# Small first loads and the gate maximum's write moved off SyncE's queue in a hybrid mLSTM and pooling decoder layer

## The chip, the cores and the metric

The kernel runs on one Trainium2 chip, on all 8 of its cores at once. The cores share no data: each runs the same program on its own part of the batch. The metric is the device time of the slowest core, in microseconds (us). The time given for a kernel is the median of several runs.

## What is computed

One inference step of one decoder layer, for a prompt of 2048 tokens (each core has one of the 8 sequences) and for 128 single sample tokens with stored state (16 rows a core). Cut to what matters:

```python
mod = silu(c) @ w_ada + b_ada                      # six vectors: sh1, sc1, ga1, sh2, sc2, ga2
hn = rmsnorm(x, g_pre1) * (1 + sc1) + sh1
z = hn @ w_in                                      # q, k, v, o (512 columns each), gates ig and fg, u (512)
# mLSTM, 4 heads of 128, causal, with a running maximum m as stabiliser:
b = cumsum(log_sigmoid(fg + b_fg)); dmat = b_t - b_s + ig_s + b_ig; m = max(b + m0, max_s dmat)
s = (q k^T) * exp(dmat - m);  num = exp(b + m0 - m) * q C0 + s v;  h = num / max(|den|, exp(-m))
h = rmsnorm(h, g_head) * sigmoid(o)
p = (windowed mean of u over 2, 4, 8, 16 tokens - u) @ w_pool * pool_scale
x = x + ga1 * rmsnorm(concat(h, p) @ w_out, g_post1)
hn2 = rmsnorm(x, g_pre2) * (1 + sc2) + sh2
x = x + ga2 * rmsnorm(square(relu(hn2 @ w_up)) @ w_down, g_post2)
```

The final states (C, n, m and the last 15 rows of u) are outputs too.

## The kernel before

One core works on its 2048 prompt rows in NT = 8 tiles of T = 256 tokens (index i; a tile has two halves j of 128). The program is a fixed order of instructions for each of the five instruction streams, written by hand in `tensor_program` (TensorE), `scalar_program` (ScalarE), `vector_program` (VectorE), `gpsimd_program` (GpSimd) and `sync_program` (SyncE). A stream goes on only when the semaphore that its next instruction waits for has come, so an instruction that waits holds up all that stand behind it in its stream. Every DMA is issued by SyncE, in one order.

**The start.** Eight pieces of 1 MB of `w_ada` (`adaA` 0 to 7) land in six staging buffers `stg`. TensorE multiplies them with silu(c) (L518); VectorE adds biases and gains (`mod(1)`, `mod(0)`), TensorE turns the result (L407) and VectorE copies it to `modT`. The first tile's rows x (`load_x(0)`, tile `xn`) are squared on ScalarE (`row_sums(0)`), scaled on VectorE (`scale_rows(0, ...)`, tile `hn`), turned on TensorE (L286), and scaled with `modT` into `hT` (`hT_half`). Between two `adaA` pieces TensorE also turns the pooling weights (`wpT`, L524) and sums the squares of the 16 sample rows (`s_sum(0)`, L431). `s_norm(0)` and `s_hT(0)` then bring the sample rows to the form that `s_proj` (L447) takes.

**The input projection.** Ten pieces of 1 MB of `w_in` follow, two for each of u, v, o, q, k, through the same staging buffers. ScalarE (L727) and VectorE (L1078) each cast half of a piece to bf16; TensorE does the first tile's products block by block as the casts come. A piece is loaded when its buffer's last content has been used.

**The small loads.** `call` (c), `xs` (sample rows), `wp`, `bg` (biases and gains, `bias(1)` and `bias(0)`: 12 DMAs), `gst` (gate columns of `w_in`), `gb`, `pscol`, and later `ghcol`, `sgb` (three times four DMAs), `n0` (four) and `bias(2)` (eight) stand between the large ones in `sync_program`.

**The maximum's bounce.** For each tile the gates (L297) give the running maximum on 4 partitions (tile `MA`; ScalarE's `decay`, L802 and L803, makes the factors beside it). It has to reach all 128 partitions. `bounce(i)` on SyncE writes `MA` to the DRAM scratch `muscr` (L1691), waits until that has landed, and reads it back spread over 128 partitions into `mub` (L1700, two DMAs of 512 KB):

```python
        def bounce(i):
            e.wait_ge(*at("decay", i))
            ...
            e.wait_ge(*at("mus", i))
            ...
                e.dma_start(out=mub[j][:, :, :, :].rearrange("p w h t -> p (w h t)"),
```

`mub` is taken by `weights` on ScalarE (L851, tile `dm`) and by `scaled_q` on GpSimd (L1536, tile `qa`); GpSimd's `mask` (L1503) comes after both, and VectorE's `masked` (L1184, tile `ST`) after that.

**The loop.** Iteration i of the main loop (0 to 6) finishes tile i and projects tile i + 1. SyncE's order in it is: loads of x, an `ada` piece, a store, `bounce(i + 1)`, and behind it a state load `Cb`, another `ada` piece, stores and the next rows x. ScalarE's order is: `forget`, `v_evac`, `head_squares(i, 0)`, `decay(i + 1)`, `state_copy`, `head_scale`, `row_squares`, `out_sums`, `o_evac(i + 1, 0)` and `o_evac(i + 1, 1)` (both L717, tile `sg`), `head_squares(i, 1)`, the copies of q and k, `weights(i + 1, ...)`, the copies of u. In iteration 6 the first pieces of `w_up` come: `up_piece(0, ...)` ahead of the bounce, `up_piece(1, ...)` behind it, and GpSimd casts them (`cast_up`, L1541), `cast_up(1, ...)` ahead of `scaled_q(7, ...)`. Then the MLP's weights are loaded and cast, and TensorE does the MLP of all tiles.

Of the kernel before, what the change touches and what calls it, by code (L numbers as in the profile page):

```python
# [9 lines left out]
ALU = mybir.AluOpType  # L10
# [3 lines left out]
D = 1024  # L14
# [65 lines left out]
def program(nc, st, G):  # L80
# [195 lines left out]
    def tensor_program(e):  # L276
# [235 lines left out]
        for k in range(8):  # L512
# [7 lines left out]
            if k == 6:  # L520
# [5 lines left out]
                s_sum(0)  # L526
# [187 lines left out]
    def scalar_program(e):  # L714
# [182 lines left out]


        e.wait_ge(*at("call"))
# [43 lines left out]
        for i in range(NT - 1):  # L943
# [15 lines left out]
            o_evac(i + 1, 1)  # L959
            head_squares(i, 1)  # L960
# [107 lines left out]
    def vector_program(e):  # L1068
# [75 lines left out]
        def hT_half(u, kk):  # L1144
# [131 lines left out]
        def s_products():  # L1276
            e.wait_ge(*at("read", "z1")); e.wait_ge(*at("s_wa")); e.wait_ge(*at("s_pool"))
# [50 lines left out]
        e.wait_ge(*at("gbf")); e.wait_ge(*at("gbi"))  # L1328
        e.tensor_scalar(out=gb[32:36, :], in0=gb[32:36, :], scalar1=-1.0, scalar2=None, op0=ALU.mult).then_inc(*sig("dve", "gb"))
        e.wait_ge(*at("full", "wpT")); e.wait_ge(*at("pscol"))  # L1330
        e.tensor_tensor(out=wpT[:, :, :], in0=h4(bank("wpT")), in1=pscol[:, :].unsqueeze(2).to_broadcast([128, 4, 128]), op=ALU.mult).then_inc(*sig("dve", "read", "wpT"))
# [4 lines left out]
        s_norm(0)  # L1336
# [3 lines left out]
        s_hT(0)  # L1340
# [141 lines left out]
    def gpsimd_program(e):  # L1482
# [65 lines left out]

        e.memset(call[:, :], 0.0).then_inc(*sig("pool", "call0"))
# [10 lines left out]
        e.memset(gb[:, :], 0.0).then_inc(*sig("pool", "zeros"))  # L1560
        e.memset(gz[:, :], 0.0)
# [17 lines left out]
        e.tensor_copy(out=wg[:, :, 32:36], in_=gst[:, :, 4:8]).then_inc(*sig("pool", "wg"))  # L1579
        const(e.memset(pmask[:, :, :, :], 1.0))  # L1580
# [56 lines left out]
    def sync_program(e):  # L1637
# [14 lines left out]
        def bias(kind):  # L1652
            if kind >= 2:
                e.wait_ge(*at("mod", kind - 2))
# [30 lines left out]
        def bounce(i):  # L1685

            e.wait_ge(*at("decay", i))
            if i >= 2:
                e.wait_ge(*at("mub", i - 2, 0)); e.wait_ge(*at("mub", i - 2, 1))
            for w in range(2):  # L1690
                e.dma_start(out=muscr[i % 2, :, w].rearrange("j h t -> h j t"),  # L1691
                            in_=MA[i % 2][:, w, :].rearrange("h (j t) -> h j t", j=2)).then_inc(*dsig("mus", "mus_", i, w))
            G.found[("mus", i)] = G.found[("mus_", i, 1)]
# [32 lines left out]
        def quads(slot, key, dst, src):  # L1726

            for g in range(4):
                e.dma_start(out=dst(g), in_=src(g)).then_inc(*dsig(slot, key + "_", g))
            G.found[(key,)] = G.found[(key + "_", 3)]  # L1730

# [6 lines left out]
        e.wait_ge(*at("call0"))  # L1738
        e.dma_start(out=call[0:NM, :], in_=c_all[:, :]).then_inc(*dsig("call", "call"))
# [3 lines left out]
        e.wait_ge(*at("zeros"))  # L1743
# [220 lines left out]
```

## Time and profile before

| | us |
|---|---|
| median of 3 runs | 886.82 (886.44 to 888.97) |
| the profiled execution | 887.34 |
| its span, first to last instruction, slowest core (4) | 885.8 |
| spans of the other cores | 871.4 to 883.7 |
| TensorE busy | 772.7 (87%) |
| VectorE, ScalarE, GpSimd busy | 391.3, 363.5, 227.6 |
| DMA, all on one queue | 141.65 MB |

The profile is of one execution. A page gives busy times for each engine and the chain of waits that ended last; the views of the trace give single instructions with their start and duration in us. In brackets behind an instruction stands how long its engine stood idle before it, and what ended that. "SPq" is a DMA issue on SyncE's queue: its duration is that of the issue, not of the transfer.

### The profile page before, as it was taken

Reading aid. Unit: us, or ns where it says so; the run is one execution under the profiler, and the core shown is the slowest. Engines: PE = TensorE matmul, PEld = TensorE weight load, DVE = VectorE, ACT = ScalarE, POOL = GpSimd, SP = SyncE. Lnnn points to the kernel's source line nnn. Section 1 sums busy time; section 2 is a strip of 40 time slices with the busy share of each in tenths; the row PEclk is TensorE's granted clock in tenths of the full one; section 3 lists DMA queues with packets and bytes.
Section 4 is the critical chain, followed back from the end, with each engine's and each line's share of the span. In section 5 each row is a group of like instructions: output and inputs, shape, how many; then the busy total and the mean of one; then the engine's idle time right before and its main releaser. Section 6 shows DMA issues by size and latency. Waiting matters only on the chain.

```text
span 885.8 us, 17784 instructions; the slowest of 8 cores (871.4 to 885.8 us)
## 1 busy us (share of the span) xinstructions
PE 772.7 (87%) x6169; PEld 533.3 (60%) x6212; DVE 391.3 (44%) x717; ACT 363.5 (41%) x777; POOL 227.6 (26%) x204
## 2 busy tenths in 40 slices
PE   2274989889889999846999999999999999999995
PEld 1142564646556566524888887568477585674862
DVE  1041434385544746566851045234353362643611
ACT  2143768567467766523330144233323233141311
POOL 3100430335143453834555240020110110101101
PEclk9568899999899999969999999999999999999998
DMA  8898759734874779974899633002022041120201
GB/s 250 246 307 263 223 189 283 266 89 74 267 267 157 253 248 280 304 237 137 254 294 307 235 118 122 1 24 75 24 85 84 24 132 37 66 79 24 72 1 48
DMA packets 83477, 142.79 MB, mean 161 GB/s; under 512 B 7002, under 2 KB 50718, under 8 KB 82350
## 3 DMA queue, kind: packets, MB, share of 16 engines
q1 hardware_dynamic: 83390, 141.65, 50.3%
q8 instruction: 52, 0.85, 0.4%
q14 instruction: 35, 0.29, 0.2%
HBM read 120.17 MB, written 21.92 MB: 160 GB/s over the span
## 4 chain that ended last, share of the span: by engine, by line
PE 71%; DMA 9%; DVE 8%; issue 5%; ACT 3%; SPq 3%; POOL 1%; DVEq 0%; ACTq 0%; POOLq 0%
PE ps L598 23%; PE ps L698 19%; PE ps L305 7%; PE ps L670 6%; PE ps L368 4%; PE ps L311 3%; DMA muscr<-MA 2%; DMA stg<-w_up 2%; DMA stg<-w_ada 2%; DMA stg<-w_in 1%; PE ps L286 1%; DMA stg<-w_out 1%; PE ps L384 1%; PE ps L421 1%; DVE mixT L1231 1%
## 5 line engine op out<-in xcount | busy, mean ns | idle before, releaser
L698 PE MATMUL ps<-wdn,fT 128*128 128x512 bf16 x750 | 165.6, 379 | 1.1 <-issue 0.2
L717 ACT ACTIVATE rl<-ps 128x512 f32<-128x512 f32 (+1 forms) x136 | 75.1, 553 | 133.1 <-PE ps L598 97.0
L698 PEld LDWEIGHTS ps<-wdn,fT 128*128 128x128 bf16 x768 | 75.1, 98 | 89.2 <-issue 0.2
L598 PE MATMUL ps<-hT,wup 128*128 128x256 bf16 (+1 forms) x1024 | 119.1, 278 | 3.5 <-DVE ST L1184 2.3
L1498 POOL TENSOR_TENSOR stg<-stg,ftmp 128x1024 f32<-128x1024 f32 x15 | 35.7, 2384 | 335.7 <-DVE ftmp L1140 335.7
L1362 DVE TENSOR_TENSOR fT<-rl 128x512 bf16<-128x512 f32 x104 | 85.5, 836 | 67.2 <-ACT rl L717 67.2
L598 PE MATMUL ps<-hTb,wup 128*128 128x256 bf16 x1024 | 113.5, 273 | 0.1
L598 PEld LDWEIGHTS ps<-hT,wup 128*128 128x128 bf16 x1024 | 100.4, 99 | 21.0 <-issue 4.5
L1140 DVE SCALAR_TENSOR_TENSOR ftmp<-ps,stat,GA 128x1024 f32<-128x1024 f32 x31 | 39.7, 1282 | 153.9 <-ACT stat L764 153.9
L598 PEld LDWEIGHTS ps<-hTb,wup 128*128 128x128 bf16 x1024 | 100.0, 98 | 12.6 <-issue 0.2
L305 PE MATMUL ps<-hT,w_in_t 128*128 128x256 bf16 x768 | 91.8, 281 | 10.8 <-ACT w_in_t L727 9.9
L720 ACT ACTIVATE junk<-ps 128x1024 bf16<-128x1024 f32 (+1 forms) x33 | 32.8, 995 | 153.0 <-PE ps L698 121.4
L305 PEld LDWEIGHTS ps<-hT,w_in_t 128*128 128x128 bf16 x768 | 76.0, 101 | 23.4 <-issue 12.8
L1498 POOL TENSOR_TENSOR xq<-xq,ftmp 128x1024 f32<-128x1024 f32 x16 | 39.1, 2442 | 109.3 <-DVE ftmp L1140 105.5
L368 PE MATMUL ps<-w_out_t,mixT 128*128 128x512 bf16 x241 | 61.0, 406 | 6.6 <-DVE modS L1103 1.9
L311 PE MATMUL ps<-w_in_t,hT 128*128 128x512 bf16 x246 | 57.5, 387 | 7.6 <-ACT w_in_t L727 4.3
L670 PE MATMUL ps<-wdn,fT 128*128 128x256 bf16 x512 | 56.2, 273 | 0.0
L670 PEld LDWEIGHTS ps<-wdn,fT 128*128 128x128 bf16 x512 | 50.0, 98 | 5.8
L368 PEld LDWEIGHTS ps<-w_out_t,mixT 128*128 128x128 bf16 x256 | 25.8, 104 | 37.1 <-issue 13.9
L311 PEld LDWEIGHTS ps<-w_in_t,hT 128*128 128x128 bf16 x256 | 24.2, 99 | 38.4 <-issue 12.7
L1161 DVE TENSOR_SCALAR hT<-ps,modT 128x256 bf16<-128x256 bf16 x48 | 16.4, 403 | 58.4 <-PE ps L305 57.3
L1536 POOL TENSOR_TENSOR qa<-qT,mub 128x512 bf16<-128x512 bf16 x16 | 18.4, 1163 | 79.6 <-ACT qT L717 68.3
(249 smaller groups left out, 917.8 us busy)
## 6 DMA issues: line engine op xcount, KB each, us to landing
stg<-w_ada SPq DMA_DIRECT2D x24, 1024.0 KB, 10.6
stg<-w_up SPq DMA_DIRECT2D x16, 1024.0 KB, 8.2
stg<-w_down SPq DMA_DIRECT2D x16, 1024.0 KB, 8.2
stg<-w_in SPq DMA_DIRECT2D x10, 1024.0 KB, 15.5
xn<-x_p SPq DMA_DIRECT2D x16, 512.0 KB, 10.9
mub<-muscr SPq DMA_DIRECT2D x16, 512.0 KB, 6.7
xq<-x_p SPq DMA_DIRECT2D x16, 512.0 KB, 7.2
x1scr<-xq SPq DMA_DIRECT2D x16, 512.0 KB, 4.6
```

Of the source, the lines that this page charges most:

```text
L305: ins = e.matmul(bk[:, h * T:(h + 1) * T], lhsT=w_in_t[:, blk, k, c:c + 128], rhs=hT[:, k, 0:T], start=(k == 0), stop=(k == 7))
L311: ins = e.matmul(bk, lhsT=hT[:, k, j * 128:(j + 1) * 128], rhs=w_in_t[:, blk, k, :], start=(k == 0), stop=(k == 7))
L368: ins = e.matmul(pv[:, half * 512:(half + 1) * 512], lhsT=mixT[i % 2][:, k, j * 128:(j + 1) * 128], rhs=w_out_t[:, k, half * 512:(half + 1 ...
L598: ins = e.matmul(bk[:, h * T:h * T + n], lhsT=wup[(m + h) // 4][:, k, (m + h) % 4 * 128:((m + h) % 4 + 1) * 128], rhs=hTm(t)[:, k, 0:n], s ...
L670: ins = e.matmul(pair("dn", t, j)[:, cb * 256:(cb + 1) * 256], lhsT=fT[t][:, k, j * 128:(j + 1) * 128], rhs=wdn[:, k, cb * 256:(cb + 1) * ...
L698: ins = e.matmul(pv[:, half * 512:(half + 1) * 512], lhsT=fT[0][:, k, j * 128:(j + 1) * 128], rhs=wdn[:, k, half * 512:(half + 1) * 512], ...
L717: e.activation(out=out, in_=src, func=func, **kws_).then_inc(*sig("act", "read", *group))
L720: e.activation(out=out, in_=in_, func=func, **kws_).then_inc(*sig("act", *ev))
L1140: e.scalar_tensor_tensor(out=ftmp[:, j, :], in0=pair(tag, i, j), scalar=stat[:, c:c + 1], in1=GA[:, :], op0=ALU.mult, op1=ALU.mult).then_i ...
L1362: e.tensor_tensor(out=dst[:, m:m + 2, :], in0=r.rearrange("p (a n) -> p a n", a=2), in1=r.rearrange("p (a n) -> p a n", a=2), op=ALU.mult) ...
L1498: e.tensor_tensor(out=x, in0=x, in1=ftmp[:, j, :], op=ALU.add).then_inc(*sig("pool", "res", tag, i, j))
L1536: e.tensor_tensor(out=qa[j][:, :, :], in0=qT[:, :, j * 128:(j + 1) * 128], in1=mub[j][:, 1, :, :], op=ALU.mult).then_inc(*sig("pool", "qa" ...
```

## The change

It changes which stream issues some DMAs and where they stand, and puts the sample rows' norm later.

- ScalarE now issues `call`, `bias(1)`, `bias(0)`, `gst` and both `gb` loads, ahead of `row_sums(0)`. GpSimd issues `xs`, `wp` and `pscol` after its first memsets, and `ghcol`, `sgb` and `n0` after the cast of the gate columns (tile `wg`).
- `bounce` is split. `max_out(i)` (the write to `muscr`) stands in ScalarE's stream: for tile 0 behind `decay(0)`, in the loop behind `o_evac(i + 1, 1)`. `max_in(i)` (wait and read) stays with SyncE, for tile 0 behind the two k pieces instead of ahead of them, in the loop where `bounce` stood.
- `bias(2)` stands behind the four `ada` pieces of kind 2.
- The sample rows' squares, root, sum, norm and turn stand later on ScalarE, VectorE and TensorE; VectorE's waits for `gb` and `wpT` stand behind `scale_rows(0, ...)` and the modulation.
- VectorE's `hT_half` waits for `modT`, and `s_products` for `n0`.

The diff, cut to its core (removed blocks whose new form is shown are left out):

```diff
@@ tensor_program
-                s_sum(0)
                 hT_T(0)
...
-        s_hT(0)
         gates(0)
         win_cast(e, "u")
         fm2("u", 0, 0, 4); fm2("u", 0, 1, 4)
+        s_sum(0)
         win_cast(e, "v")
         tm("v", 0, 0, 2); tm("v", 0, 1, 2)
         gt(0)
+        s_hT(0)
@@ scalar_program
+        def max_out(i):
+            e.wait_ge(*at("decay", i))
+            if i >= 2:
+                e.wait_ge(*at("mub", i - 2, 0)); e.wait_ge(*at("mub", i - 2, 1))
+            for w in range(2):
+                e.dma_start(out=muscr[i % 2, :, w].rearrange("j h t -> h j t"),
+                            in_=MA[i % 2][:, w, :].rearrange("h (j t) -> h j t", j=2)).then_inc(*dsig("mus", "mus_", i, w))
+            G.found[("mus", i)] = G.found[("mus_", i, 1)]
...
+        e.wait_ge(*at("call0"))
+        e.dma_start(out=call[0:NM, :], in_=c_all[:, :]).then_inc(*dsig("call", "call"))
         e.wait_ge(*at("call"))
...
+        bias(1); bias(0)
+        e.dma_start(out=gst[:, :, :], in_=w_in[:, 2048:2056].rearrange("(k p) n -> p k n", p=128)).then_inc(*dsig("gst", "gst"))
+        e.wait_ge(*at("zeros"))
+        e.dma_start(out=gb[0:4, :], in_=b_ig.rearrange("(h o) -> h o", o=1)).then_inc(*dsig("gbi", "gbi"))
+        e.dma_start(out=gb[32:36, :], in_=b_fg.rearrange("(h o) -> h o", o=1)).then_inc(*dsig("gbf", "gbf"))
         row_sums(0)
...
         decay(0)
+        max_out(0)
...
             o_evac(i + 1, 1)
+            max_out(i + 1)
             head_squares(i, 1)
@@ vector_program
-        e.wait_ge(*at("gbf")); e.wait_ge(*at("gbi"))
...
         scale_rows(0, 0); scale_rows(0, 1)
         mod(1)
         mod(0)
         turn(0)
-        s_norm(0)
+        e.wait_ge(*at("gbf")); e.wait_ge(*at("gbi"))
...
         cast_win("v", 1)
+        s_norm(0)
         cast_win("o", 0); cast_win("o", 1)
+        s_hT(0)
@@ gpsimd_program
+        e.wait_ge(*at("zeros"))
+        quads("xs", "xs", lambda g: xs[32 * g:32 * g + NS, :], lambda g: x_s[:, g * 256:(g + 1) * 256])
+        e.dma_start(out=wp[:, :, :], in_=w_pool.rearrange("g c d -> c g d")).then_inc(*dsig("wp", "wp"))
+        e.dma_start(out=pscol[:, :], in_=pool_scale.rearrange("(g c) -> c g", c=128)).then_inc(*dsig("ps", "pscol"))
...
+        e.dma_start(out=ghcol[:, :], in_=g_head.rearrange("(c o) -> c o", o=1)).then_inc(*dsig("gh", "ghcol"))
+        quads("sg", "sgb0", lambda h: sgb[32 * h:32 * h + 32, 0:1], lambda h: b_ig[h:h + 1].partition_broadcast(32))
...
+        quads("sn", "n0", lambda h: n0[32 * h:32 * h + NS, :], lambda h: sn[:, h * 128:(h + 1) * 128])
@@ sync_program
-            if name == "q":
-                bounce(0)
+        max_in(0)
         load_x(2)
...
-        bias(2)
         for p in range(4):
             ada_piece(2, p)
+        bias(2)
         out_piece(0); out_piece(1)
-        bounce(1)
+        max_in(1)
         out_piece(2); out_piece(3)
...
-                bounce(i + 1)
+                max_in(i + 1)
```

SyncE's queue from the last two `adaA` pieces (`stg0`, `stg1` of `w_ada`) to the first `w_in` pieces, before:

```order
L1644 DMA stg0_51<-w_ada 128x2048
L1644 DMA stg1_52<-w_ada 128x2048
L1658 DMA bg_111<-b_ada 32x256
L1660 DMA bg_111<-g_pre1 32x256
...
L1658 DMA bg_111<-b_ada 32x256 x4
L1749 DMA gst_87<-w_in 128x8x8
L1750 DMA gb_90<-b_ig 4x1
L1751 DMA gb_90<-b_fg 4x1
L1752 DMA pscol_93<-pool_scale 128x4x1
L1644 DMA stg2_53<-w_in 128x4x512
```

In the changed kernel nothing stands between `stg1` of `w_ada` and `stg2` of `w_in`. The same queue around the two k pieces (`stg4`, `stg5` of `w_in`), before and then changed:

```order
L1644 DMA stg3_137<-w_in 128x4x512
L1691 DMA muscr<-MA0_81 4x2x128 x2
L1700 DMA mub0_75<-muscr 128x1024
L1700 DMA mub1_76<-muscr 128x1024
L1644 DMA stg4_138<-w_in 128x4x512
L1644 DMA stg5_139<-w_in 128x4x512
L1672 DMA xn_135<-x_p 128x1024 x2
L1763 DMA ghcol_92<-g_head 128x1
```

```order
L1687 DMA stg3_137<-w_in 128x4x512
L1687 DMA stg4_138<-w_in 128x4x512
L1687 DMA stg5_139<-w_in 128x4x512
L1735 DMA mub0_75<-muscr 128x1024
L1735 DMA mub1_76<-muscr 128x1024
L1714 DMA xn_135<-x_p 128x1024 x2
L1687 DMA stg0_51<-w_ada 128x2x1024
```

The write of `MA` has left this queue, and its read stands behind the k pieces. ScalarE's stream in the loop, where the write now stands (`sg` is o's evacuation, `sq` is `head_squares`):

```order
 L717 ACTIVATE sg_56<-ps 128x512
+L912 DMA muscr<-MA1_82 4x2x128 x2
 L859 ACTIVATE sq_130<-ps 128x516
 L863 ACTIVATE Cbf_132<-Cst_131 128x516
```

The write is issued after `sg`, and `sq` stands behind it.

## Rows read from the trace of the kernel before

**Rows 1.** Busy time by stretch, PE, PEld, DVE, ACT, POOL; PEclk, DMA share, GB/s.

```profile
0.00:36.00 36.00, 9.07 (x104) 4.75 (x104) 3.01 (x12) 7.74 (x12) 8.70 (x33) 0.86 0.88 276
36.00:42.00 6.00, 3.20 (x22) 1.93 (x22) 0.00 (x0) 0.47 (x2) 0.24 (x2) 0.50 0.38 69
45.00:72.00 27.00, 17.68 (x102) 10.79 (x101) 11.99 (x25) 14.89 (x27) 1.28 (x8) 0.69 0.97 316
72.00:78.00 6.00, 5.99 (x36) 3.50 (x35) 0.86 (x2) 2.63 (x4) 0.00 (x0) 0.87 0.42 94
...
342.00:358.00 16.00, 14.98 (x153) 12.32 (x155) 7.34 (x20) 11.48 (x30) 4.43 (x3) 1.00 0.93 292
```

**Rows 2.** SyncE's queue in order of time, 18 to 42 us.

```profile
18.17 4.44 SPq L1644 DMA_DIRECT2D stg<-w_ada  x2
...
37.85 4.34 SPq L1644 DMA_DIRECT2D stg<-w_in  x4
```

**Rows 3.** The chain of waits, 63 to 89 us: start, us, what.

```profile
63.79 10.58 DMA muscr<-MA
...
76.44 12.01 DMA stg<-w_in
```

**Rows 4.** TensorE in order of time, 36 to 99 us.

```profile
36.78 1.93 PE L518 MATMUL ps<-stg,siluT 128*32 128x256 f32 x16 [7.75 <-DMA stg<-w_ada]
...
46.34 1.94 PE L518 MATMUL ps<-stg,siluT 128*32 128x256 f32 x16
...
89.94 5.65 PE L305 MATMUL ps<-hT,w_in_t 128*128 128x256 bf16 x32 [9.87 <-ACT w_in_t L727]
```

**Rows 5.** VectorE in order of time, 42 us.

```profile
42.18 0.14 DVE L1329 TENSOR_SCALAR gb<-gb 4x1 f32<-4x1 f32 x1 [24.48 <-DMA gb<-b_fg]
```

**Rows 6.** ScalarE in order of time, 28 to 93 us.

```profile
28.55 1.06 ACT L744 ACTIVATE junk<-xn 128x1024 bf16<-128x1024 f32 x1 [15.69 <-DMA xn<-x_p]
...
90.44 2.44 ACT L851 ACTIVATE dm<-mub,uc 128x128 f32<-128x128 f32 x8
```

**Rows 7.** SyncE's queue around the bounce, iterations 2 and 6.

```profile
190.27 0.61 SPq L1691 DMA_DIRECT2D muscr<-MA  x2
192.46 0.89 SPq L1700 DMA_DIRECT2D mub<-muscr  x2
...
335.03 0.62 SPq L1691 DMA_DIRECT2D muscr<-MA  x2
340.05 0.90 SPq L1700 DMA_DIRECT2D mub<-muscr  x2
...
341.52 1.80 SPq L1644 DMA_DIRECT2D stg<-w_up  x2
```

**Rows 8.** ScalarE in order of time, iteration 2 of the loop.

```profile
197.56 0.58 ACT L717 ACTIVATE sg<-ps 128x512 f32<-128x512 f32 x1
...
206.01 2.43 ACT L851 ACTIVATE dm<-mub,uc 128x128 f32<-128x128 f32 x8
...
210.57 0.60 ACT L717 ACTIVATE uext<-ps 128x512 f32<-128x512 f32 x1 [1.15 <-PE ps L305]
```

**Rows 9.** The tile `mub`, 0 to 190 us: its DMAs.

```profile
DMA to landing us min/median/max: 5.9/6.8/9.4
```

**Rows 10.** ScalarE, iteration 6: the last evacuation of o.

```profile
344.00 0.58 ACT L717 ACTIVATE sg<-ps 128x512 f32<-128x512 f32 x1
```

**Rows 11.** GpSimd in order of time, 358 to 362 us.

```profile
358.13 1.89 POOL L1541 CAST wup<-stg 128x2048 bf16<-128x2048 f32 x1 [2.85 <-DMA stg<-w_up]
359.99 2.28 POOL L1536 TENSOR_TENSOR qa<-qT,mub 128x512 bf16<-128x512 bf16 x2
```

**Rows 12.** VectorE in order of time, 363 us.

```profile
363.03 0.69 DVE L1184 TENSOR_TENSOR ST<-ps,dm 128x512 bf16<-128x512 f32 x1 [5.38 <-POOL dm L1503]
```

**Rows 13.** Core 1 in order of time, SyncE and GpSimd in iteration 6.

```profile
332.11 0.90 SPq L1700 DMA_DIRECT2D mub<-muscr  x2
...
346.68 2.28 POOL L1536 TENSOR_TENSOR qa<-qT,mub 128x512 bf16<-128x512 bf16 x2
```

More of the change, by code:

```diff
@@ L896, in s_squares, with bias @@
             e.activation(out=sA[:, :], in_=src, func=AF.Square, accum_out=sst[:, 0:1]).then_inc(*sig("act", "s_ss", which))
+        def bias(kind):
+            for g in range(4):
+                c = g * 256
+                e.dma_start(out=bg[32 * g:32 * g + 32, kind % 2, 0, :], in_=b_ada[kind * D + c:kind * D + c + 256].partition_broadcast(32)).then_inc(*dsig("bg%d" % (kind % 2), "bgp", kind, g, 0))
+                if kind in GNAME:
+                    e.dma_start(out=bg[32 * g:32 * g + 32, kind % 2, 1, :], in_=gvec[GNAME[kind]][c:c + 256].partition_broadcast(32)).then_inc(*dsig("bg%d" % (kind % 2), "bgp", kind, g, 1))
+            G.found[("bg", kind)] = G.found[("bgp", kind, 3, 1 if kind in GNAME else 0)]
+        def max_out(i):
[8 more added lines that the diff above has]
+        e.dma_start(out=call[0:NM, :], in_=c_all[:, :]).then_inc(*dsig("call", "call"))
         e.wait_ge(*at("call"))
@@ L1159, in hT_half @@
             which = 0 if u < 8 else 1
+            e.wait_ge(*at("modT", which))
             for k in range(4 * kk, 4 * kk + 4):
@@ L1335, in vector_program @@
         turn(0)
-        s_norm(0)
+        e.wait_ge(*at("gbf")); e.wait_ge(*at("gbi"))
+        e.tensor_scalar(out=gb[32:36, :], in0=gb[32:36, :], scalar1=-1.0, scalar2=None, op0=ALU.mult).then_inc(*sig("dve", "gb"))
         cast_win("u", 0)
@@ L1339, in vector_program @@
         cast_win("u", 1)
-        s_hT(0)
+        e.wait_ge(*at("full", "wpT")); e.wait_ge(*at("pscol"))
+        e.tensor_tensor(out=wpT[:, :, :], in0=h4(bank("wpT")), in1=pscol[:, :].unsqueeze(2).to_broadcast([128, 4, 128]), op=ALU.mult).then_inc(*sig("dve", "read", "wpT"))
         cast_win("v", 0)
@@ L1547, in cast_down, with quads @@
             e.tensor_copy(out=wdn[:, 8 * q:8 * q + 8, cb * 256:(cb + 1) * 256], in_=staged(("dnp", cb, q), 8)).then_inc(*sig("pool", "dnc", cb, q))
+        def quads(slot, key, dst, src):
+            for g in range(4):
+                e.dma_start(out=dst(g), in_=src(g)).then_inc(*dsig(slot, key + "_", g))
+            G.found[(key,)] = G.found[(key + "_", 3)]
         e.memset(call[:, :], 0.0).then_inc(*sig("pool", "call0"))
@@ L1683, in load_xq, with max_in @@
             e.dma_start(out=xqb(i, j), in_=rows(x_p, n)).then_inc(*dsig("xq%d" % (n % 3), "xq", i, j))
[L1685 to L1693, printed above, removed]
+        def max_in(i):
             e.wait_ge(*at("mus", i))
@@ L1724, in ada_first @@
             piece(("adaA", k), w_ada[k * 128:(k + 1) * 128, 0:2 * D].rearrange("p (k n) -> p k n", k=1), 1)
[L1726 to L1730, printed above, removed]
         def up_piece(blk, half):
```

31 lines of the change are left out of this document (7 added, 24 removed).

## The prediction

> **What bounds the kernel now.** TensorE is busy 87% of the span, so a change pays only where TensorE stands idle. I read the page's slices first: TensorE's thin stretches are the first 90 us and 340 to 400 us. The windows by stretch come next. Up to 36 us the DMA engines carry 276 GB/s, the ramp at the start included, and from 45 to 72 us 316 GB/s at a share of 0.97; between the two, at 36 to 42 us, only 69, and at 72 to 78 us only 94 [rows 1]. So the start is a stream of weights through full DMA engines, with two holes in it. SyncE's queue shows what makes the first: it has issued the last two `w_ada` pieces by 22.61 us and issues the first `w_in` piece at 37.85 us, with 16 small DMAs between [rows 2]. The chain of waits shows the second: the bounce's write takes 10.58 us to land behind the stream, the two k pieces stand behind it in SyncE's order, and the last lands at 88.45 us [rows 3]. TensorE has idled 9.87 us when it starts on k at 89.94 us [rows 4]. A third wait lies beside the first: `gb`, one of the small loads, holds VectorE for 24.48 us, to 42.18 us [rows 5], and `hn` stands behind that in its order, though x has been on ScalarE since 28.55 us [rows 6].
>
> **The change part by part.** All times are those of the profiled execution, 887.34 us, 0.5 above the median of the runs (0.06%, no matter). What a measurement can tell from no change is about 0.3%, 2.7 us.
>
> *The stream without holes.* Up to and with the second k piece, 18 pieces of 1024 KB, four halves of x of 512 KB and 804 KB of small loads are moved: 21.8 MB. By 36 us 36 x 276 = 9.9 MB of it have moved [rows 1]. The other 11.9 MB at 316 GB/s take 37.5 us: k is there at 73.5 us, or at 72 if SyncE, which no longer waits for `call`'s memset, starts 1.5 us sooner. I take 73, against 88.45: 15.4 us sooner. The stream doesn't starve for buffers: u and v go to buffers used by 30 us, o to those of the last `w_ada` pieces (used by about 43, with v and x still in the queue), q and k to those of u and v, cast by about 53. The other end is the 292 GB/s of another full stretch [rows 1]: 40.5 us, k at 76.5, a gain of 12.
>
> *TensorE's chain ahead of k* must keep up. `hn` now follows ScalarE's roots, at about 33 us, ahead of the seventh `w_ada` piece (36.78), so the transposes close up, and the eighth piece, which ended at 48.28 [rows 4], ends at about 43.5. The sample rows' norm leaves VectorE's path to `hT` too. TensorE's busy time from 45 to 78 us is 17.68 + 5.99 = 23.7 us [rows 1]; begun 5 us sooner and done without waits it would end at 64. So the landing of k decides, and this part is hidden; with an earlier k it would be the next bound.
>
> *`mub` behind k.* The read of 1 MB now queues behind the k pieces and lands 1.05 MB / 316 GB/s = 3.3 us after them, at 76.5. `weights` on ScalarE waits for it, with the copies of k and the next tile's `hT` behind. Before, `weights` began 2.0 us after k's landing, at 90.44 [rows 6]; now it begins 3.5 after. TensorE's next tile waits for that `hT`, so 1.5 us are given back. Start: 15.4 - 1.5 = **13.9 us gained**; bounds 10 and 16.
>
> *The issues themselves.* ScalarE takes 15 DMAs before x arrives, where it stood idle for 15.69 us [rows 6], or 1.05 us for each. SyncE spent 15.2 us on its 16, 0.95 each [rows 2]: they fit, and 5 us more would still let `hn` meet the `w_ada` piece at 36.78. No row shows GpSimd issuing. It takes 6 DMAs and then 17 more; of the 33 us from 45 to 78 it was busy for 1.3 [rows 1]. At SyncE's 0.95 us the 17 take 16, at twice that 32, hidden either way. The sample rows' later norm has some 25 us until `s_proj`. Each tile's write costs ScalarE what it cost SyncE, 0.61 us [rows 7], beside TensorE's products: nothing, or 4 us in all if every one were on the path.
>
> *The bounce in the loop.* The write used to follow `decay` at once; now it waits until o is evacuated. In iteration 2 that is 198.14 [rows 8] instead of 190.27 [rows 7], 7.9 us later. Write to read took 2.2 us there [rows 7], and `mub` lands 6.8 us (5.9 to 9.4) after its issue [rows 9]: 207.1, for `weights` at 206.01 [rows 8]. Behind `weights` ScalarE waited 1.15 us for u from TensorE [rows 8], which takes that up. Tiles 2 to 6 stand much alike; I charge 1 us for the five together. For tile 1 and `bias(2)` the places hardly move: nothing, give or take 1.
>
> *Iteration 6.* Here SyncE holds `up_piece(1, ...)` behind the bounce, and GpSimd's order puts `cast_up(1, ...)` ahead of `qa`. The write moves from 335.03 [rows 7] to 344.58 [rows 10]. The DMA engines are nearly empty by then, since SyncE may issue nothing else, so the write lands in some 2 us and the read goes out at 347, not at 340.05. `w_up`, issued at 341.52 [rows 7], goes out at 348.5. The cast of its second piece started at 358.13 and held `qa` to 359.99 [rows 11]; VectorE's `masked` stood idle for 5.38 us for the mask behind that [rows 12]. So the path goes through this load, and 7 us on SyncE are 7 us on it, less what emptier DMA engines give: 5 MB at 316 instead of 292 GB/s [rows 1] are 1.3 us. **6 us lost**. On core 1 the step from read to `qa` took 14.6 us [rows 13], here 19.9 [rows 7, 11]; if the load came as fast here, the loss would be 1.5. Bounds 1.5 and 7.
>
> The sum: 887.3 - 13.9 + 1 + 6 = 880.4; by the median, **880 us**, 0.8% faster. Its own range is 876 to 884.
>
> The bounce is where a rule and rows have to be weighed. The write takes 10.58 us behind the stream [rows 3], and 2.2 us with its issue in an emptier queue [rows 7]; no row shows it on a queue of its own. At the start the sum doesn't hang on that: at 58 + 10.6 = 69 us it would still be in before k. In the loop, rival A is what it does if it waits as long as before. The Trainium skill, DMA: Bandwidth & Descriptors, section Issuing engines are not separate DMA queues, says that DMAs run on the same 16 DMA engines whichever engine starts them, and that starting them on several saves only the time of the issue, usually small. By that rule the later write gains nothing on its way and rival A's time is the one to expect; the rows of one queue neither bear it out nor speak against it.
>
> **Rivals.**
>
> *A. The later bounce binds in every tile (slower).* Its place is `weights(i + 1)` on ScalarE. If the write needs, in the loop's traffic, the 5.0 us of iteration 6 (335.03 to 340.05 [rows 7]) and the read 6.8, `mub` comes at 198.1 + 11.8 = 209.9, 3.9 after 206.01 and 2.8 beyond the 1.15; five tiles make 14, iteration 6 another 7: 887.3 - 13.9 + 21 = **894 us**, and 907 with the longest read, 9.4. It costs from 9.0 us for write and read, and eats the whole gain from 9.0 + 6.9 / 5 = 10.4. For it: iteration 2 stands at 9.0 already. Against it: the slow write of iteration 6 shared its queue with loads that will have landed by the later issue.
>
> *B. Iteration 6 costs little.* The write lands at once and the `w_up` pieces, with less beside them, land as on core 1: 1.5 us lost, **875 us**. For it: four cores took some 15 us for that step. Against it: this core sets the metric, and it took 19.9 [rows 7, 11].
>
> *C. The stream runs slower.* Small packets from three queues could hold it to the 276 GB/s of the first stretch [rows 1]: 11.9 MB take 43 us, k comes at 79, 8 us are gained at the start and 7 lost later: **886 us**. Against it: the same packets were in the stream before.
>
> *D. The small loads stay on the path.* If each of GpSimd's 17 later issues takes over some 3 us, its mask for tile 0 comes after `mub`; at 4 us each that is 17 us, 897 us in all. It would take four times SyncE's price.
>
> **How the numbers follow.** Forecast 0.52, A 0.13, B 0.17, C 0.16, D 0.02. Faster by over 2.7 us (under 884.1): nearly all of the forecast, B and a little of C: 0.71. Within 2.7 us: most of C, 0.14. Slower: A, D and the rest: 0.15. The range, 873 to 888, takes in B and C and the bounds of the start (16 gained and 1.5 lost: 873; 10 gained and 8 to 10 lost: 885 to 888), and leaves out A and D.
>
> **What would show it.** Right: the DMA engines at about 300 GB/s from 6 to 73 us without a hole, the k block near 75 us, and the next tile's gates (L297) 14 us sooner than before. In the loop `qa` waits 1 to 4 us for `mub`, `dm` hardly. In iteration 6 the lead over the kernel before shrinks by some 6 us, at the second `w_up` cast. Wrong: a lead of less than 10 us at those gates, waits of `dm` for `mub` of several us in most tiles, or no loss in iteration 6.

## The result and the profile after

| | before | after |
|---|---|---|
| median of 20 runs of each on one chip, us | 887.29 | 891.10 |
| ratio after / before | | 1.0051 (1.0029 to 1.0072) |
| profiled execution, us | 887.34 | 888.71 |
| its span, slowest core | 885.8 (core 4) | 887.3 (core 5) |
| spans of the other cores | 871.4 to 883.7 | 874.7 to 886.8 |

The change makes the kernel 0.5% slower; 880 us were forecast. (Some executions of every kernel run slower on the cores of one die; the ratios, here and below, leave them out.) To find where the gain went, five places of the program are read from all 8 cores of a profiled execution, and the median over the cores is taken: the cast of the last k piece (L727), the gates (L297) of tile 1 and of tile 7, tile 7's `qa` (L1564, L1536 before), and the span.

```
              k cast   gates(1)   gates(7)   qa(7)   span
before          86.2       97.0      320.8   352.2   877.3
after           83.6       94.4      320.6   357.8   883.7
```

The next tile's gates come 2.6 us sooner, not 14. The lead is used up by tile 7, and the step from there to `qa` takes 37.2 us in place of 31.4.

**The start.** The windows of the slowest core (columns as in [rows 1]):

```profile
0.00:36.00 36.00, 7.57 (x93) 4.68 (x97) 3.01 (x12) 6.86 (x9) 12.47 (x39) 1.00 0.84 242
36.00:84.00 48.00, 31.07 (x194) 18.11 (x187) 15.90 (x31) 19.98 (x37) 12.69 (x36) 0.75 0.93 292
48.00:50.00 2.00, 0.05 (x1) 0.00 (x0) 1.78 (x6) 1.57 (x4) 2.00 (x4) 1.00 0.47 143
30.00:36.00 6.00, 6.00 (x85) 3.38 (x81) 0.68 (x8) 2.32 (x5) 0.00 (x0) 1.00 0.69 146
```

Up to 36 us the DMA engines now carry 242 GB/s where they carried 276 [rows 1]; then 292 up to 84 us, where the sum had 316. The hole at 36 to 42 us is gone, but there is one at 30 to 36 (146 GB/s), and a dip at 48 to 50 (share 0.47). The chain of waits names the first cause:

```profile
1.05 0.95 POOL call L1583
2.08 19.25 DMA call<-c_all
21.39 1.28 ACT L720
...
29.46 6.54 PE ps L518 x80
```

`call`, 68 KB, takes 19.25 us to land. SyncE no longer waits for the memset of `call`, so it issues its `w_ada` pieces at 1.06 us, ahead of ScalarE's `call` at 2.08. SyncE's queue and GpSimd's issues, in order of time:

```profile
1.06 3.66 SPq L1687 DMA_DIRECT2D stg<-w_ada  x6
4.76 1.42 SPq L1714 DMA_DIRECT2D xn<-x_p  x2
31.50 2.02 SPq L1687 DMA_DIRECT2D stg<-w_ada  x2
34.34 1.24 SPq L1687 DMA_DIRECT2D stg<-w_in  x2
```

```profile
4.21 2.14 POOL L1580 DMA_DIRECT2D xs<-x_s  x4 [0.63 <-POOL gb L1594]
6.35 0.80 POOL L1597 DMA_DIRECT2D wp<-w_pool  x1
21.13 0.77 POOL L1598 DMA_DIRECT2D pscol<-pool_scale  x1 [13.99 <-issue]
```

The last two `w_ada` pieces wait for staging buffers that TensorE frees only once it has silu(c): they go out at 31.50 us, not at 18.17 [rows 2], and the first `w_in` piece at 34.34, only 3.5 us sooner than before. GpSimd stood for 14 us at one small DMA; nothing on the path waited for that one.

**Iteration 6.** ScalarE writes, SyncE reads, GpSimd casts and VectorE's `masked` waits:

```profile
340.09 0.63 ACTq L912 DMA_DIRECT2D muscr<-MA  x2
```

```profile
341.96 0.88 SPq L1735 DMA_DIRECT2D mub<-muscr  x2
...
343.41 2.27 SPq L1687 DMA_DIRECT2D stg<-w_up  x2
```

```profile
355.58 1.89 POOL L1569 CAST wup<-stg 128x2048 bf16<-128x2048 f32 x1 [10.27 <-DMA stg<-w_up]
360.22 1.89 POOL L1569 CAST wup<-stg 128x2048 bf16<-128x2048 f32 x1 [2.74 <-DMA stg<-w_up]
362.07 2.28 POOL L1564 TENSOR_TENSOR qa<-qT,mub 128x512 bf16<-128x512 bf16 x2
```

```profile
365.11 0.69 DVE L1212 TENSOR_TENSOR ST<-ps,dm 128x512 bf16<-128x512 f32 x1 [10.90 <-POOL dm L1531]
```

From write to read it takes 1.9 us (5.0 in [rows 7]), but both stand later, and the two `w_up` pieces behind the read go out 1.9 us later than in [rows 7] though the core's gates for tile 7 were ahead (323.4 us against 325.9). Counted from those gates, on median cores, the write moves from 9.1 to 16.7 us, the read from 14.1 to 18.6, the first `w_up` piece behind it from 15.4 to 20.0, and the cast of the second from 28.8 to 35.1. The cast that holds `qa` waits 10.27 us; `masked` waits 10.90 us, where it waited 5.38 [rows 12].

### The profile page after: what moved, and what is told of

Same layout as the page of the kernel before. It is cut to its first block, busy times and chain, and to the rows that moved or that the text cites. A ratio compares the mean times of both kernels' runs of the same rounds, so it can differ in the third digit from the quotient of the medians.

```text
span 887.3 us, 17845 instructions; the slowest of 8 cores (874.7 to 887.3 us)
## 1 busy us (share of the span) xinstructions
PE 778.5 (88%) x6212; PEld 533.3 (60%) x6212; DVE 389.1 (44%) x717; ACT 364.2 (41%) x777; POOL 239.2 (27%) x227
## 4 chain that ended last, share of the span: by engine, by line
PE 68%; DMA 10%; DVE 7%; SPq 5%; issue 4%; ACT 3%; POOL 1%; DVEq 0%; ACTq 0%; POOLq 0%
PE ps L598 23%; PE ps L698 19%; PE ps L305 7%; PE ps L670 6%; PE ps L368 4%; SPq L1687 3%; DMA stg<-w_ada 2%; PE ps L311 2%; DMA call<-c_all 2%; DMA stg<-w_in 2%; DMA stg<-w_up 2%; DMA x1scr<-xq 1%; PE ps L286 1%; DVE mixT L1259 1%; PE ps L421 1%
## 5 line engine op out<-in xcount | busy, mean ns | idle before, releaser
L698 PE MATMUL ps<-wdn,fT 128*128 128x512 bf16 x768 | 167.6, 379 | 0.0
L311 PE MATMUL ps<-w_in_t,hT 128*128 128x512 bf16 x256 | 63.7, 406 | 8.5 <-ACT w_in_t L727 3.8
L368 PE MATMUL ps<-w_out_t,mixT 128*128 128x512 bf16 x256 | 64.2, 408 | 4.3 <-DVE modS L1130 1.9
L1564 POOL TENSOR_TENSOR qa<-qT,mub 128x512 bf16<-128x512 bf16 x16 | 18.6, 1163 | 82.4 <-DMA mub<-muscr 70.5
```

The lines of the kernel that those rows point to most:

```text
L311: ins = e.matmul(bk, lhsT=hT[:, k, j * 128:(j + 1) * 128], rhs=w_in_t[:, blk, k, :], start=(k == 0), stop=(k == 7))
L368: ins = e.matmul(pv[:, half * 512:(half + 1) * 512], lhsT=mixT[i % 2][:, k, j * 128:(j + 1) * 128], rhs=w_out_t[:, k, half * 512:(half + 1 ...
L698: ins = e.matmul(pv[:, half * 512:(half + 1) * 512], lhsT=fT[0][:, k, j * 128:(j + 1) * 128], rhs=wdn[:, k, half * 512:(half + 1) * 512], ...
```

## The experiments

Twelve kernels ran, in three groups of four, each group on one chip beside runs of the kernel before (medians 888.10, 886.76 and 889.23 us). The profiled executions gave these medians over the cores, with each kernel's time and its ratio to the kernel before:

```
                   k cast gates(1) gates(7)  qa(7)   time    ratio (95% interval)
e1_call_sp           80.9     91.4    316.4  355.4  891.52  1.0052 (1.0011 to 1.0093)
e2_call_only         87.0     97.7    322.7  353.1  888.07  0.9989 (0.9957 to 1.0021)
e3_loop_sp           85.3     96.4    320.9  351.4  886.41  0.9992 (0.9959 to 1.0025)
e4_both              81.1     91.9    316.0  347.0  881.19  0.9883 (0.9779 to 0.9987)
e5_read_after_k      77.6     93.0    319.6  351.0  884.35  0.9984 (0.9970 to 0.9998)
e6_up_first          82.2     93.0    319.8  348.1  885.06  0.9970 (0.9940 to 0.9999)
e7_call_up           80.1     90.5    318.1  347.3  881.11  0.9938 (0.9918 to 0.9959)
e8_small_sp          79.0     89.3    315.1  346.5  880.05  0.9926 (0.9902 to 0.9949)
e9_combined          78.3     89.0    315.6  344.7  878.60  0.9849 (0.9791 to 0.9906)
e10_bounce0          81.8     93.2    322.6  353.8  884.45  0.9951 (0.9914 to 0.9988)
e11_loads            85.3     96.4    321.2  352.8  887.40  0.9970 (0.9920 to 1.0021)
e12_x_after_k        78.7     88.6    319.8  347.7  882.14  0.9915 (0.9879 to 0.9951)
```

Each row is one profiled execution, and the groups ran on different chips. How far such rows can be trusted is seen where kernels have the same program up to the k cast: the changed kernel, e3 and e6 have it at 83.6, 85.3 and 82.2 us, e1, e4 and e7 at 80.9, 81.1 and 80.1, e8 and e9 at 79.0 and 78.3. So a difference of less than some 3 us between two single rows says nothing by itself; the means of these three sets, 83.7, 80.7 and 78.7, say more. The loop varies as much: e10 has the loop of the kernel before, and takes 229.4 us from tile 1's to tile 7's gates where that took 223.8.

### e1_call_sp and e2_call_only: who issues `call`

```diff
@@ sync_program of the changed kernel (e1); e2 is the reverse, in the kernel before
+        e.wait_ge(*at("call0"))
+        e.dma_start(out=call[0:NM, :], in_=c_all[:, :]).then_inc(*dsig("call", "call"))
         for k in range(6):
             ada_first(k)
```

> The changed kernel with one edit: SyncE issues the load of c first, as before the change. Theory 1 (c's load, behind six w_ada pieces, cost the start): c lands by 8 us instead of 21, TensorE's first w_ada products start near 16 us instead of 29.5, the seventh piece is issued near 18 us instead of 31.5, k lands near 73 us and the next tile's gates (L297) stand near 84 to 87 us on the median core, 94.4 in the changed kernel; the run is 8 to 10 us below the changed kernel, near 0.99 of the kernel before. Rival (the start is bound elsewhere, by three queues or by ScalarE's and GpSimd's issues): gates at 92 or later, within 2 us of the changed kernel.

> The kernel before with one edit: ScalarE issues the load of c, everything else as before. Theory 1: c lands near 21 us, the last two w_ada pieces are issued 13 us later, and with 16 small DMAs still ahead of w_in on SyncE's queue the gates of the next tile (L297) come 9 to 13 us later than before (97.0 on the median core, so 106 to 110): 1.010 to 1.015 of the kernel before. Rival (c's later landing is hidden by the stream): within 0.3% of the kernel before.

In e1 ScalarE's table load, the first thing behind `call`, starts at 8.1 us (median) instead of 21.4, and the first `w_in` piece goes out at 22.5 instead of 34.5. Of these 12 us only 2.7 arrive at the k cast and 3.0 at the gates: the stream, not its issue, sets the pace from there. The time stayed as the changed kernel's; the step to `qa` grew from 37.2 to 39.0 us. The expected 8 to 10 us did not show. In e2 the late `call` (its chain begins at 18.1 us instead of 8.2) costs nothing that can be measured, because behind it SyncE still spends its 15 us on small loads.

```profile
18.75 1.28 ACT L720 ACT_TABLE_LOAD   x1 [18.75 <-DMA call<-c_all]
```

So the late `call` is real, but it is worth 3 us at the gates and not the whole loss, and in e1's time nothing of it shows.

### e3_loop_sp and e4_both: who writes the maximum in the loop

```diff
@@ scalar_program and sync_program: tiles 2 to 7 (e3: alone; e4: with e1's edit)
-            max_out(i + 1)
+            if not (i + 1 >= 2):
+                max_out(i + 1)
...
         def max_in(i):
+            if i >= 2:
+                e.wait_ge(*at("decay", i))
+                e.wait_ge(*at("mub", i - 2, 0)); e.wait_ge(*at("mub", i - 2, 1))
+                for w in range(2):
+                    e.dma_start(out=muscr[i % 2, :, w].rearrange("j h t -> h j t"),
...
             e.wait_ge(*at("mus", i))
```

> The changed kernel with one edit: for tiles 2 to 7 SyncE writes the maximum again, right after decay, as before; tiles 0 and 1 stay with ScalarE. Theory 2 (the later write holds the w_up pieces behind it in iteration 6): up to iteration 6 nothing or up to 2 us changes, and from the last gates to GpSimd's qa for tile 7 the median core takes 31.4 us as before, 37.2 in the changed kernel; the run is 6 us below the changed kernel, near 0.998 of the kernel before. Rival (qa is late because the stream of w_up is slower in this kernel): the step stays above 35 us and the run within 2 us of the changed kernel.

> The changed kernel with both edits, c's load and the writes of tiles 2 to 7 on SyncE. If the two costs add: 14 to 16 us below the changed kernel, 0.985 to 0.989 of the kernel before. If they are one cost seen twice, or if the cores of a pair take the gain from each other: less than 11 us below the changed kernel.

The step from tile 7's gates to `qa` is 30.5 us in e3 and 31.0 in e4 (31.4 before, 37.2 in the changed kernel). That is the 6 us of iteration 6, and the time falls with it, by about 5 us. e4 has both repairs, and its median stands 6.9 us below that of the kernel before. By the medians it lies 10 us below the changed kernel where 14 to 16 were expected; its ratio, 0.9883, is in the expected 0.985 to 0.989. With four runs and an interval that reaches to 0.9987 this doesn't decide whether the two repairs add up. With `call` in time and the loop repaired, k is still cast at 81 us, not at 73: something in the stream itself was still unexplained.

### e5_read_after_k and e12_x_after_k: what stands behind k

```diff
@@ sync_program, on e4 (e5)
+        e.wait_ge(*at("win", "k", 1, "act")); e.wait_ge(*at("win", "k", 1, "dve"))
         max_in(0)
         load_x(2)
@@ sync_program, on e9 (e12)
         max_in(0)
+        e.wait_ge(*at("win", "k", 1, "act")); e.wait_ge(*at("win", "k", 1, "dve"))
         load_x(2)
```

> The version e4 (both edits: call first on SyncE's queue, the loop's writes of the maximum back on SyncE), and SyncE waits until both engines have cast the second k piece before it issues max_in(0) and load_x(2). Theory 1 (what stands behind k in the same queue shares the DMA engines with it, so that k lands late): in e4's slowest core 23.2 MB had moved when k landed at 81.2 us, 1.4 MB more than stood ahead of it; without that, k is cast 3 to 4.7 us sooner, at a median of 76.5 to 78 us against 81.1 in e4, with the two k casts close behind the q casts. mub then lands 5 to 6 us behind k, and the next tile's gates, at 91.9 in e4, move by -1 to +3 us. Rival (only the stream's rate sets it, 300 instead of 316 GB/s): k is cast at 81 as in e4, and the next tile's gates come 4 to 6 us later, time 3 to 6 us above e4's 881.2.

> e9 with SyncE waiting for the casts of the second k piece before load_x(2) alone; the read of the maximum stays right behind k. Theory 1 (what stands behind k shares with it): k is cast 0.5 to 2 us sooner than in e9 (part of the 1.4 MB that overtook it was x), the next tile's gates 0 to 1.5 us sooner, time within 1.5 us of e9's. Rival (x(2) then comes late and the loads behind it too): the next tile's gates as in e9, and tiles 1 or 2 later by 2 us or more.

In e5 k is cast at 77.6 us, 3.5 us sooner than in e4. That is the time of `mub`'s 1.05 MB at 300 GB/s. So the read, issued behind the k pieces in the same queue, moves ahead of their last bytes. The bytes that had moved when the second k piece had landed say so without regard to the time. Up to that moment, on the slowest cores of e5 and of the changed kernel (columns as in [rows 1]):

```profile
0.00:80.40 80.40, 39.11 (x280) 22.25 (x281) 19.31 (x43) 26.80 (x45) 26.20 (x75) 0.79 0.88 272
```

```profile
0.00:85.90 85.90, 39.30 (x290) 23.27 (x290) 18.91 (x43) 26.84 (x45) 25.15 (x75) 0.86 0.90 273
```

These are 21.9 and 23.5 MB. On every core of e5 it is 22.0 MB, some 0.2 more than the prediction counted ahead of the read; in the changed kernel the median core has 22.9 and in e4 23.3. So in the changed kernel 0.9 MB overtook k, 3 us at 300 GB/s, and in e4 some 0.4 more. In e5 this is paid back: `mub` itself then lands late, and the gates come 1.1 us later than in e4. e12 holds back only the 1 MB of x behind `mub`; k comes no sooner than in e9 (78.7 against 78.3) and still has 22.9 MB moved when it lands, the read's 0.9 among them, so at least there x is not what overtook k. Tiles 2 to 7 come some 4 us later, as the rival said. The slowest core of e5, SyncE's queue; the read now starts where `mub` had nearly landed in e4 (`weights` at 83.81 us there):

```profile
81.77 0.81 SPq L1741 DMA_DIRECT2D mub<-muscr  x2
82.68 1.39 SPq L1713 DMA_DIRECT2D xn<-x_p  x2
```

### e8_small_sp: GpSimd's 17 later small loads

```diff
@@ gpsimd_program, on e4
-        e.dma_start(out=ghcol[:, :], in_=g_head.rearrange("(c o) -> c o", o=1)).then_inc(*dsig("gh", "ghcol"))
-        quads("sg", "sgb0", lambda h: sgb[32 * h:32 * h + 32, 0:1], lambda h: b_ig[h:h + 1].partition_broadcast(32))
...
@@ sync_program
         max_in(0)
         load_x(2)
+        e.dma_start(out=ghcol[:, :], in_=g_head.rearrange("(c o) -> c o", o=1)).then_inc(*dsig("gh", "ghcol"))
+        quads("sg", "sgb0", lambda h: sgb[32 * h:32 * h + 32, 0:1], lambda h: b_ig[h:h + 1].partition_broadcast(32))
...
```

> e4 with GpSimd's 17 later small loads (ghcol, sgb, n0) back on SyncE behind load_x(2), as in the kernel before. Theory 1 (small packets of other queues are not what slows the stream; they take their 0.1 MB's time wherever they are): k is cast within 1 us of e4's 81.1 us, the DMA engines carry 295 to 302 GB/s from 36 to 78 us as in e4 (299), and the next tile's gates stay within 1.5 us of 91.9. Rival C of the prediction (small packets of several queues slow the stream): with 17 of them gone from 45 to 80 us the rate is 308 GB/s or more, and k is cast 2 us or more sooner.

The rival, which is rival C of the prediction, is borne out, by a narrow margin in this one row: from 36 to 78 us the median core carries 307 GB/s instead of e4's 297 (308 were asked for), from 42 to 72 us 312 instead of 293, k is cast 2.1 us sooner and the next gates 2.6. The sets say the same more firmly: k at 80.7 us on average in e1, e4 and e7, 78.7 in e8 and e9. Where the rate is lost, the windows of e4's and e9's slowest cores show (e9 has the same loads on SyncE):

```profile
48.00:54.00 6.00, 3.71 (x19) 2.49 (x20) 3.29 (x8) 2.96 (x6) 6.00 (x11) 0.53 0.83 265
```

```profile
48.00:54.00 6.00, 4.96 (x31) 3.60 (x32) 3.20 (x7) 4.00 (x8) 1.49 (x7) 0.72 0.99 320
```

and GpSimd's issues in e4 lie in that window:

```profile
46.94 2.40 POOL L1579 DMA_DIRECT2D sgb<-b_ig  x4
49.34 2.47 POOL L1579 DMA_DIRECT2D sgb<-b_fg  x4
51.80 1.94 POOL L1579 DMA_DIRECT2D sgb<-sm  x4
53.73 2.05 POOL L1579 DMA_DIRECT2D n<-sn  x4
```

While GpSimd issues them, at 0.5 us each, the share of the DMA engines falls to 0.83 on this core. Over the 17 issues it is 0.86 to 0.98 on e4's eight cores and 0.77 to 0.96 on those of e3 and the changed kernel, so some cores hardly lose; from 46 to 56 us it is 0.98 to 1.00 on all sixteen cores of e8 and e9. The stream wasn't short of work: four or more pieces were always on their way. It isn't the small loads' volume: from 36 to 78 us that queue moved 0.04 MB and took 0.9% of the engines' time. What slows the other queue isn't settled, and e8 changes two things at once: SyncE issues these loads in GpSimd's place, and 25 us later (71.94 to 81.3 us on e8's slowest core, the last of them behind k), so that the issuer's part and that of the place in the stream are not told apart.

### e10_bounce0 and e11_loads: each part of the start alone

```diff
@@ scalar_program, the kernel before (e10; bounce(0) then only reads)
         decay(0)
+        e.wait_ge(*at("decay", 0))
+        for w in range(2):
+            e.dma_start(out=muscr[0, :, w].rearrange("j h t -> h j t"),
...
@@ sync_program (e10)
-            if name == "q":
-                bounce(0)
+        bounce(0)
         load_x(2)
@@ scalar_program, the changed kernel with e1's edit (e11; max_in then writes and reads, as bounce did)
-        max_out(0)
...
-            max_out(i + 1)
@@ sync_program (e11)
+            if name == "q":
+                max_in(0)
-        max_in(0)
         load_x(2)
```

> The kernel before with one part of the change: tile 0's write of the maximum is issued by ScalarE behind decay(0), and its read stands behind both k pieces. All small loads and all later bounces stay. Theory 1 (the second hole is worth 4.2 us, and the reads that now share the engines with k take most of it back): k is cast at 83 to 85 us (86.2 before) and the next tile's gates at 95 to 96.5 (97.0), time within 2 us of the kernel before. Rival (the prediction's price, a hole's full length and no sharing): k at 80 to 81, gates at 92 to 93, time 4 to 5 us below.

> The other part of the start alone: the small loads issued by ScalarE and GpSimd as in the change, call first on SyncE, and every bounce (tile 0's too, between q and k) by SyncE as in the kernel before. Theory 1 (the first hole is worth 3 to 4.7 us; the second one stays): k is cast at 82 to 84 us, the next tile's gates at 92.5 to 95, time 2 to 5 us below the kernel before. Rival (the second hole takes back what the first gave, since the write still waits for decay and lands behind the stream): k at 86 as before, time as before.

The split of tile 0's bounce, made alone in the kernel before, gives 4.4 us at the k cast and 3.8 at the gates: more than theory 1 said, less than the prediction's price. By tile 2's gates nothing of it is left in the profiled execution (133.1 us against 132.5), yet the runs are 0.5% faster (0.1 to 0.9), where the whole change makes the kernel slower. The moved loads alone give 0.9 us at the k cast and 0.6 at the gates, and no gain in time that the interval shows: here the rival is right. The first hole is filled, but the second one is still there, since the write waits for `decay` and lands behind the stream. Windows of e11's slowest core, 36 to 42 and 72 to 78 us:

```profile
36.00:42.00 6.00, 3.63 (x29) 2.39 (x30) 1.42 (x2) 0.19 (x1) 0.00 (x0) 0.50 0.98 312
...
72.00:78.00 6.00, 6.00 (x33) 3.29 (x32) 0.69 (x1) 2.16 (x4) 0.00 (x0) 0.77 0.58 127
```

### e6_up_first and e7_call_up: what stands behind the read in iteration 6

```diff
@@ sync_program, on the changed kernel (e6), and with e1's edit (e7)
+            if i == 6:
+                up_piece(1, 0); up_piece(1, 1)
             if i:
                 max_in(i + 1)
...
-            if i == 6:
-                up_piece(1, 0); up_piece(1, 1)
```

> The changed kernel with one edit: in iteration 6 SyncE issues up_piece(1, 0) and up_piece(1, 1) ahead of max_in(7), so that the weights of the up projection no longer stand behind the read of the maximum. ScalarE still writes the maximum late in every tile. Theory 1 (the loop's loss is those two pieces behind the bounce, nothing else): the step from tile 7's gates to its qa falls from 37.2 us to 31 or less, tiles 2 to 6 stay as in the changed kernel, and the time is 5 to 8 us below it, 884 to 886. Rival (the later write itself is what makes qa late): the step stays at 35 us or more, with qa waiting for mub in place of the cast, and the time is within 2 us of the changed kernel.

> e6 with call issued first by SyncE as well: ScalarE keeps all the writes of the maximum, and differs from e4 in that alone and in the order of up_piece(1, .). Theory 1 (the late write costs nothing in tiles 1 to 6, and its own queue lands it in 1.4 us): tiles 2 to 6 within 1 us of e4's, the step from tile 7's gates to qa at 31 us or less, time 879 to 882, as e4 or 1 to 2 us below. Rival (late writes cost a little in every tile): tile 7's gates at 317 or later against 316.0 in e4, and the time 2 us or more above e4's.

The step to `qa` falls from 37.2 to 28.3 us in e6, below the 31.4 of the kernel before, although ScalarE still writes late. So against the kernel before the late write itself costs nothing in iteration 6; what costs is that the `w_up` pieces stand behind the read. SyncE and GpSimd on e6's slowest core:

```profile
334.03 2.90 SPq L1687 DMA_DIRECT2D stg<-w_up  x2
343.45 0.88 SPq L1735 DMA_DIRECT2D mub<-muscr  x2
```

```profile
343.71 1.89 POOL L1569 CAST wup<-stg 128x2048 bf16<-128x2048 f32 x1 [0.77 <-DMA stg<-w_up]
350.95 1.16 POOL L1564 TENSOR_TENSOR qa<-qT,mub 128x512 bf16<-128x512 bf16 x1 [5.34 <-DMA mub<-muscr]
```

Now `qa` waits 5.34 us for `mub`, and still starts 11 us sooner on this core than on the changed kernel's slowest. e7's time is 881.11, as e4's. Its tile 7 comes at 318.1, 2.1 later than e4's though it led by 1.4 at tile 1: between tiles 4 and 5 it takes 42.3 us where e4 takes 37.7. The gates are as the rival said, the time is as theory 1 said. The changed kernel takes no longer there (38.6) than the kernel before (38.9), so the late write isn't shown to be the cause, and that one step isn't settled.

### e9_combined: the version that comes out

The changed kernel with the edits of e1, e3, e8 and e6.

> All that helped, in one kernel: the changed kernel with call first on SyncE's queue (e1), the loop's writes of the maximum back on SyncE (e3), GpSimd's 17 later small loads back on SyncE behind load_x(2) (e8), and up_piece(1, .) ahead of the read in iteration 6 (e6). Theory 1 (the start's gain and iteration 6 add up): next tile's gates at 89 to 90 us, the step from tile 7's gates to qa 28 to 29 us as in e6, time 877 to 880, ratio to the kernel before 0.989 to 0.992. Rival (up_piece early only moves the wait to SyncE's later issues): time as e8, 880 to 882.

878.60 us (871.54 to 893.70 in 6 runs), 1.5% faster than the kernel before by the ratio (0.9 to 2.1), 1.2% by the medians. The gates stand at 89.0, the step to `qa` at 29.1 and the time at 878.6, as theory 1 had it; the ratio is lower than it said. It beats both kernels. Against e8 (880.05, on another chip) the gain isn't resolved.

## Why the prediction was wrong

**The sign was wrong by one step, the stream without holes.** The step said that k is there at 73 us, 15.4 sooner than before. In the changed kernel it is cast at 83.6 (median core), 2.6 sooner. The 73 was worked out from the slowest core's rows, where k came at 88.45 us; so by the gain 12.8 us are missing, and against the 73 itself 10.6 on the median core. At the gates 2.6 us came of the 13.9 forecast for the start; that alone moves the forecast of 880.4 to 891.7, where 891.1 were measured. The runs tell these parts of the 10.6 apart, on median cores, each taken by itself (no run has all three repairs, so that they add up is not shown):

- `call` lands late: 2.7 us (e1 against the changed kernel; 3.0 between the sets of three). The prediction counted that SyncE "starts 1.5 us sooner" as a gain and never asked what `call` would then stand behind. It moved this load to another stream without a price.
- The read of the maximum gets ahead of k's last bytes: 3.5 us (e5 against e4; 3.1 against the mean of e1, e4 and e7; 3 us by the bytes). The prediction put its 3.3 us behind k, where only 1.5 of them would count. It took "behind in the queue" for "after".
- The small loads that GpSimd issues slow the stream: 2.1 us (e8 against e4; 2.0 between the sets). This was rival C, given 0.16. Its argument against, that the same packets were in the stream before, didn't hold for these 17: in the kernel before they were issued between 75 and 89 us, behind k in the same queue, and in the changed kernel between 35 and 57, in the midst of the stream.
- The other 2.3 us no run tells apart. One part is the rate: 316 GB/s is one core's best stretch [rows 1]; the median core of e9, without these dips, carries 311 from 42 to 72 us, and that of the kernel before 300.

The two holes themselves add up, but to a third of the 15.4 us: e10 and e11 alone give 4.4 and 0.9 us at k, e4 with both 5.1.

**TensorE's chain ahead of k** and **`mub` behind k.** From the k cast to the next gates it takes 10.8 us before and after, so nothing was added there; the 1.5 us came ahead of k, not behind it.

**The issues themselves** were to cost nothing. For ScalarE that holds: it takes 0.45 us for each DMA. GpSimd takes 0.5 us for each, far from rival D's 3 us, but the stream lost by them.

**The bounce in the loop.** The read of iteration 2 goes out 8.0 us later (194.7 against 186.7, median core); 7.9 were forecast. From tile 1's to tile 7's gates it takes 226.2 us in place of 223.8. Of these 2.4 us 1.8 lie between tile 1 and tile 2, where the prediction had nothing, give or take 1, and 0.6 behind that, where it had 1. Beside e10's 229.4, with the loop of the kernel before, none of this is shown to be the late write's. Rival A needed 14 us there and is out: on the slowest core `qa` waits for `mub`, `dm` hardly:

```profile
  POOL qa L1564: 37.4, 8
  POOL dm L1531: 1.4, 3
  ACT dm L851: 1.3, 1
```

(The tile `mub`, 100 to 330 us: who waited for it, us in all, and how many times.) `qa` waited for it 11.2 us in two waits in the kernel before. 4.7 us for each wait is a little over the forecast's 1 to 4, and GpSimd has room for it.

How long the write takes hangs on what the DMA engines carry beside it. In iteration 6 write to read takes 1.9 us on ScalarE's queue and 4.7 on SyncE's (e3, slowest core), but in these stretches the engines' share is 0.23 in the first case and 0.82 in the second. With two `w_up` pieces under way beside it ScalarE's takes 3.4 to 6.6 us too (the cores of e7). And for tile 5, where the engines carry next to nothing, it takes 1.8 or 1.9 us on every core of both kernels, on either queue. So the short write in the loop isn't the other queue's doing. At the start it is in part. There the stream is full in both kernels, the median core needs 11.1 us from write to read before and 6.2 after (6.0 in e10), though the read has to wait for the issue of k as well. The slowest core of the changed kernel:

```profile
64.24 0.66 ACTq L912 DMA_DIRECT2D muscr<-MA  x2
```

```profile
70.96 4.27 SPq L1735 DMA_DIRECT2D mub<-muscr  x2
```

The Trainium skill, DMA: Bandwidth & Descriptors, section Issuing engines are not separate DMA queues, says that starting DMAs on several engines saves only the time of the issue. In the loop these traces agree; for the write at the start they show 5 us more than that, which the sum, as the prediction said, didn't hang on. `call`, which took 19 us instead of 6 on ScalarE's queue, gained nothing by the move and cost 3 us at the gates.

**Iteration 6** was right in mechanism, the load behind the read, and e3 and e6 show it from two sides. That the size came out as well, 5.8 us for 6, is in part luck: the prediction had the `w_up` pieces go out 7 us later and 1.3 us given back by emptier DMA engines, but counted from tile 7's gates they go out 4.6 later and the second one's cast starts 6.3 later, so the load took 1.7 us longer, not less. It is the step that turned a small gain into a loss: 2.6 us won at the start less 2.4 in the loop and 5.8 here come to a loss of 5.6 us, and the spans' medians differ by 6.4, the times by 3.8.

## What to carry to other kernels

Before a load is moved to another engine's queue, ask what it will stand behind on the DMA engines, and not only who is free to issue it: here 68 KB on an empty queue took 19 us behind 6 MB that had started 1 us before. An order by queue isn't an order of landing: what is issued right behind a piece can take the DMA engines from its last bytes, here for 3 us. When a wait in a queue is moved later, look at everything issued behind it; the remedy here (e6) was to put the independent load ahead of the wait rather than to move the wait back. And before a short transfer is put down to a queue of its own, look at what the DMA engines carried beside it.

## What was not expected of the hardware

- A DMA of 68 KB on ScalarE's own queue, issued 1.02 us after SyncE began on 6 MB, landed after 19.25 us. Later small loads on that queue landed in some 3 us (`bg`, 32 KB) in the changed kernel, where the stream had run out of pieces (share 0.44 to 0.81 from 26 to 36 us), but took 9 us beside the full stream (median core of e1), no less than on SyncE's queue in the kernel before (10).
- GpSimd stood 13.99 us between two small DMA issues at 7 us while the DMA engines were full, and nothing in the program made it wait there. It stood for 12 to 15 us on every core of every kernel in which it issues these loads.
- While GpSimd issued 17 small DMAs, SyncE's stream stood at 265 GB/s for 6 us (e4) where it had 320 without them (e9), in the changed kernel's slowest core at 143 for 2 us. Some cores lost next to nothing.
- The read of 1.05 MB issued behind the k pieces moved, for 0.9 MB of it, before they had landed, and cost them 3 to 3.5 us.
